# A retention scan split between VectorE and Pool, and fixed PSUM banks for the attention queries

**Profile.** One profiled execution on the slowest core, in us unless ns is written; L12 is line 12 of the kernel. 1 busy time (PEld: TensorE's weight loads), 2 busy tenths in 40 slices (PEclk: granted clock), 3 DMA queues, 4 the chain that ended last, 5 costly groups with the idle time before them and its releaser, 6 DMA issues.

```text
span 2385.5 us, 26569 instructions; the slowest of 8 cores (2376.6 to 2385.5 us)
## 1 busy us (share of the span) xinstructions
PE 1593.3 (67%) x7786; PEld 766.2 (32%) x7786; DVE 1032.5 (43%) x1623; ACT 813.5 (34%) x1428; POOL 207.9 (9%) x252
## 2 busy tenths in 40 slices
PE   0373346777889957334777789993636798547795
PEld 0241133222364425113322236442313243322242
DVE  1255423455324445542455523444443743535543
ACT  2331222756512232122376641212323522234421
POOL 3000010000011100001000001110001022010020
PEclk9786657999999978665898989996666899767897
DMA  9901482000156740006100025592107279225492
GB/s 143 152 2 20 63 110 54 18 10 18 27 63 73 87 52 7 12 5 103 27 19 9 27 32 63 75 117 78 36 11 103 36 89 148 30 43 79 49 122 51
DMA packets 222084, 134.92 MB, mean 57 GB/s; under 512 B 20028, under 2 KB 214894, under 8 KB 221880
## 3 DMA queue, kind: packets, MB, share of 16 engines
q0 software_dynamic: 198016, 110.12, 36.5%
q1 hardware_dynamic: 23928, 23.10, 3.4%
HBM read 219.83 MB, written 12.98 MB: 98 GB/s over the span
## 4 chain that ended last, share of the span: by engine, by line
PE 56%; DVE 20%; ACT 8%; issue 8%; DMA 7%; DVEq 1%; ACTq 0%; SPq 0%; POOL 0%; POOLq 0%
PE ps L284 54%; DVE arena L308 6%; ACT arena L290 6%; DVE arena L302 5%; DVE arena L293 4%; DMA sb_ws<-w_mod 2%; DVE arena L297 2%; PE ps L287 2%; DMA arena<-xin 1%; DVE arena L305 1%; ACT L290 1%; ACT sb_hT L290 1%; DVEq L153 1%; DMA arena<-s 1%; DMA sb_ws<-w_krp 1%
## 5 line engine op out<-in xcount | busy, mean ns | idle before, releaser
L290 ACT ACTIVATE arena<-ps 128x512 bf16<-128x512 f32 (+4 forms) x1070 | 569.8, 565 | 1106.3 <-PE ps L284 884.0
L284 PE MATMUL ps<-arena 128*128 128x512 bf16 (+5 forms) x1536 | 381.5, 378 | 386.8 <-DVE arena L293 291.6
L284 PE MATMUL ps<-sb_hT,sb_ws 128*128 128x512 bf16 (+2 forms) x2544 | 625.8, 398 | 5.6 <-DVE arena L302 4.5
L293 DVE TENSOR_TENSOR arena<-ps,arena 128x512 f32<-128x512 f32 (+3 forms) x348 | 236.1, 689 | 409.9 <-PE ps L284 291.5
L284 PEld LDWEIGHTS ps<-sb_hT,sb_ws 128*128 128x128 bf16 (+2 forms) x2544 | 260.1, 104 | 334.1 <-issue 77.5
L284 PEld LDWEIGHTS ps<-arena 128*128 128x128 bf16 (+3 forms) x1536 | 137.2, 109 | 630.7 <-issue 601.5
L308 DVE RECIPROCAL arena<-ps 64x512 f32<-64x512 f32 x48 | 161.0, 3355 | 180.9 <-PE ps L284 180.7
L284 PE MATMUL ps<-arena,sb_ws 128*128 128x512 bf16 (+1 forms) x672 | 161.4, 393 | 16.9 <-DVE arena L293 10.1
L287 PE MATMUL ps<-sb_ident,arena 128*128 128x128 f32 (+1 forms) x264 | 63.4, 401 | 159.9 <-DVE arena L305 73.6
L284 PE MATMUL ps<-sb_ws,sb_hT 128*128 128x256 bf16 x960 | 124.1, 300 | 59.1 <-ACT sb_hT L290 51.3
L290 ACT ACT_TABLE_LOAD x75 | 96.2, 1283 | 186.6 <-PE ps L284 164.7
(11 more groups left out here) (62 smaller groups left out, 819.1 us busy)
## 6 DMA issues: line engine op xcount, KB each, us to landing
sb_ws<-w_in POOLq DMA_DIRECT2D x100, 512.0 KB, 9.7
sb_ws<-w_mod POOLq DMA_DIRECT2D x24, 512.0 KB, 31.0
sb_ws<-w_br POOLq DMA_DIRECT2D x48, 256.0 KB, 9.0
sb_ws<-w_out POOLq DMA_DIRECT2D x16, 512.0 KB, 10.2
arena<-xin SPq DMA_DIRECT2D x12, 512.0 KB, 8.4
y<-arena SPq DMA_DIRECT2D x12, 512.0 KB, 2.7
sb_ws<-w_qu POOLq DMA_DIRECT2D x16, 288.0 KB, 15.9
sb_ws<-w_rqd POOLq DMA_DIRECT2D x8, 512.0 KB, 16.8
```

Of the source, the lines that this page charges most:

```text
L284: S.op("pe", lambda e: e.matmul(out, lhsT=lhsT, rhs=rhs, start=start, stop=stop), rd, wr)
L290: S.op("act", lambda e: e.activation(out=out, in_=in_, func=func, **kw), rd, wr)
L293: S.op("dve", lambda e: e.tensor_tensor(out=out, in0=in0, in1=in1, op=op), rd, wr)
```

**Old kernel.**

| what | before |
| --- | --- |
| time, median of 3 | 2387.46 us (lowest 2387.1) |
| profiled execution, its own time | 2387.05 us |
| its span on the slowest core (core 4) | 2385.5 us |
| PE busy / DVE / ACT / POOL | 67% / 43% / 34% / 9% |
| chain that ended last: PE / DVE / ACT / issue / DMA | 56% / 20% / 8% / 8% / 7% |
| granted TensorE clock, core 4 | 0.81 of full speed |
| reciprocals 64x512 on DVE | 48, mean 3355 ns |

**Computes.**

```python
kv = jnp.einsum('bnjhd,jh,bnjhe->nbhde', kc, zeta, vc)

def step(s, kv_n):
    return s * chunk_decay[None, :, None, None] + kv_n, s

s_final, s_before = lax.scan(step, s0.astype(dt), kv)
o_cross = jnp.einsum('bnihd,nbhde->bnihe', qc, s_before) * xi[None, None, :, :, None]
...
o_fw, s_f = retention_dir(rq, rk, rv, log_g[0], s0f)
o_bw, s_b = retention_dir(rq[:, ::-1], rk[:, ::-1], rv[:, ::-1], log_g[1], s0b)
o_r = head_norm(o_fw + o_bw[:, ::-1]).reshape(B, T, RET_W)
...
s = jnp.einsum('bqhd,bkhd->bhqk', qn, k_nope) + jnp.einsum('bqhd,bkd->bhqk', qr, k_rope)
p = jax.nn.softmax(s.astype(jnp.float32) * scale, axis=-1).astype(v.dtype)
return jnp.einsum('bhqk,bkhd->bqhd', p, v)
```

**Change tried.** The scan's decay and keep factors are multiplied once per head into `dk`. The forward scan stays on VectorE with one operation a chunk, the backward scan goes to Pool with two operations a chunk; Pool takes its chunk products from `KVs`, a copy in SBUF that ScalarE makes of the lower half of banks 6 and 7. The masked states `Sin` are made afterwards, by one VectorE product for each direction. The two directions of `R` and `Sin` are tracked separately. In the attention, the query projections get banks 4 and 5 for good, and `nb()` there rotates over banks 0 to 3.

```diff
     def nb():
-        i = st["rot"]
-        st["rot"] = (i + 1) % 6
+        i = st["rot"] % st.get("nrot", 6)
+        st["rot"] = i + 1
         return i
...
+    def pool_ts(out, in0, s1, op0, rd, wr):
+        S.op("pool", lambda e: e.tensor_scalar(out=out, in0=in0, scalar1=s1, scalar2=None, op0=op0), rd, wr)
+
+    def pool_tt(out, in0, in1, op, rd, wr):
+        S.op("pool", lambda e: e.tensor_tensor(out=out, in0=in0, in1=in1, op=op), rd, wr)
...
                 R, RB = aget([128, NC + 2, 128], F32, "R")
+                RBB = Buf("Rb")
...
                 Sin, SIN = aget([128, NC, 128], F32, "Sin")
+                SINB = Buf("Sinb")
...
+                KVs, KVSB = aget([128, NC, 128], F32, "KVs")
+                dk, DKB = aget([128, NC], F32, "dk")
+                tmpb, TMPB = aget([128, 128], F32, "tmpb")
...
                     dma(R[0:64, 0, :], D["s0"][l, 0, h], (), [RB])
-                    dma(R[64:128, NC, :], D["s0"][l, 1, h], (), [RB])
+                    dma(R[64:128, NC, :], D["s0"][l, 1, h], (), [RBB])
...
                     jf, jb = l * 8 + h, l * 8 + 4 + h
+                    ts(dk[0:64, :], keep[0:64, j, 0, 0:NC], gC[0:64, jf:jf + 1], ALU.mult, [KEEP, GC], [DKB])
+                    ts(dk[64:128, :], keep[64:128, j, 1, 0:NC], gC[64:128, jb:jb + 1], ALU.mult, [KEEP, GC], [DKB])
+                    for q4 in range(len(kvb)):
+                        act(KVs[64:128, q4 * 4:(q4 + 1) * 4, :], bank(kvb[q4])[64:128, :].rearrange("p (c e) -> p c e", c=4),
+                            AF.Copy, [PSB[kvb[q4]]], [KVSB])
                     for n in range(NC):
                         b = kvb[n // 4]
-                        ts(Sin[0:64, n, :], R[0:64, n, :], keep[0:64, j, 0, n:n + 1], ALU.mult, [RB, KEEP], [SIN])
-                        stt(R[0:64, n + 1, :], Sin[0:64, n, :], gC[0:64, jf:jf + 1], bank(b)[0:64, (n % 4) * 128:(n % 4 + 1) * 128],
-                            ALU.mult, ALU.add, [SIN, GC, PSB[b]], [RB])
+                        stt(R[0:64, n + 1, :], R[0:64, n, :], dk[0:64, n:n + 1], bank(b)[0:64, (n % 4) * 128:(n % 4 + 1) * 128],
+                            ALU.mult, ALU.add, [RB, DKB, PSB[b]], [RB])
                     for n in range(NC - 1, -1, -1):
-                        b = kvb[n // 4]
-                        ts(Sin[64:128, n, :], R[64:128, n + 1, :], keep[64:128, j, 1, n:n + 1], ALU.mult, [RB, KEEP], [SIN])
-                        stt(R[64:128, n, :], Sin[64:128, n, :], gC[64:128, jb:jb + 1], bank(b)[64:128, (n % 4) * 128:(n % 4 + 1) * 128],
-                            ALU.mult, ALU.add, [SIN, GC, PSB[b]], [RB])
-                    rsum(srs, Sin, [SIN], [SRS])
+                        pool_ts(tmpb[64:128, :], R[64:128, n + 1, :], dk[64:128, n:n + 1], ALU.mult, [RBB, DKB], [TMPB])
+                        pool_tt(R[64:128, n, :], tmpb[64:128, :], KVs[64:128, n, :], ALU.add, [TMPB, KVSB], [RBB])
+                    tt(Sin[0:64], R[0:64, 0:NC, :], keep[0:64, j, 0, 0:NC].unsqueeze(2).broadcast_to([64, NC, 128]), ALU.mult,
+                       [RB, KEEP], [SIN])
+                    tt(Sin[64:128], R[64:128, 1:NC + 1, :], keep[64:128, j, 1, 0:NC].unsqueeze(2).broadcast_to([64, NC, 128]), ALU.mult,
+                       [RBB, KEEP], [SINB])
+                    rsum(srs, Sin, [SIN, SINB], [SRS])
...
-                    tt(Sc, Sin, srs.unsqueeze(2).broadcast_to([128, NC, 128]), ALU.add, [SIN, SRS], [SCB])
+                    tt(Sc, Sin, srs.unsqueeze(2).broadcast_to([128, NC, 128]), ALU.add, [SIN, SINB, SRS], [SCB])
...
-                    bA = nb()
+                    bA = 4
...
-                    bB = nb()
+                    bB = 5
...
                 bc = 0
+                st["nrot"] = 4
                 for hg in range(2):
...
+                st["nrot"] = 6
```

More of the change, by code:

```diff
@@ L466, in body @@
                 R, RB = aget([128, NC + 2, 128], F32, "R")
+                RBB = Buf("Rb")
+                RBB.r = dict(RB.r)
+                st["pbufs"].append(RBB)
                 Sin, SIN = aget([128, NC, 128], F32, "Sin")
+                SINB = Buf("Sinb")
+                SINB.r = dict(SIN.r)
+                st["pbufs"].append(SINB)
                 Scs = [aget([128, NC, 128], BF16, f"Sc{i}") for i in range(2)]
                 srs, SRS = aget([128, NC], F32, "srs")
+                KVs, KVSB = aget([128, NC, 128], F32, "KVs")
+                dk, DKB = aget([128, NC], F32, "dk")
+                tmpb, TMPB = aget([128, 128], F32, "tmpb")
                 AT = [aget([128, 512], BF16, f"AT{i}") for i in range(2)]
@@ L544, in stage_a @@
                     dma(D["o_ret"][l, SLOT0[j]:SLOT0[j] + ns, h, 64:128, :].rearrange("s p e -> p s e"),
-                        R[64:128, 0:NC, :].rearrange("p (s two) e -> p s two e", two=2)[:, :, 0, :], [RB], ())
+                        R[64:128, 0:NC, :].rearrange("p (s two) e -> p s two e", two=2)[:, :, 0, :], [RBB], ())
                 def stage_b(h):
```

**Effect.** Change in run time: -2.5%.

The changed kernel takes 2327.84 us (median of 10 runs, lowest 2324.0) against 2387.28 us in the same rounds before; the ratio is 0.9747, with a 95% interval of 0.9736 to 0.9759. The forecast was 2307 us with a range of 2260 to 2370 us: the direction and the range held, and the gain was 59 us where 80 us had been forecast. Three of the ten runs of each kernel were slow ones, by some 2% or more, and the ratio goes by the others.

What follows compares the result with a forecast made beforehand. TensorE was taken to set the pace in both changed places, standing idle for VectorE; 2387 us less 70 us (attention) and 10 us (retention) gave about 2307 us, range 2260 to 2370 us.

Steps and rivals of the forecast that it cites:

- The attention's term: Attention: fixed banks 4 and 5 end TensorE's wait for VectorE; 55 us of waiting plus 15 us of slowed-clock matmuls, 70 us.
- the 55 us: Attention: the part of the score matmuls' 59.5 us wait for VectorE that was counted as saved.
- Retention's term: Retention's exposed heads: backward scan on Pool at 1.3 us a step shortens TensorE's idle time, worth 10 us.
- The break-even of about 1.5 us a step: Retention scan: Pool's time per step at which moving the backward scan neither gains nor loses.
- The estimate of 1.2 us a step: Retention scan on Pool: step time estimated from the skill's 1.96 ratio for a two-input add, near the 1.3 us taken.
- The way to not faster: Retention: Pool's dependent steps take 2.5 us, eating the attention's gain, about 2390 us; within 2% 0.25, slower 0.09.

**Why the prediction was right in the end and wrong in its parts.**

**The main cause, outright.** The kernel became faster because TensorE no longer stops in the attention for a PSUM bank that VectorE has not emptied. With the bank assignment alone, and the old scan, the kernel took 2330.8 us; with the scan split alone it took 2385.7 us; the whole change took 2327.8 us, and the kernel before 2387 to 2391 us. The bank of a query projection is read by the rope products, which stood on VectorE behind a 3.36 us reciprocal. In the rotation over six banks that same bank was soon due for a score, and since TensorE works in order, everything behind that score stood too. With the rope products put ahead of the reciprocal and the six banks kept, the kernel took 2340.9 us, so it is this order, and not the number of score banks, that cost all but some 10 us of the time. Those 10 us lie in the two short layers, where the turned order makes the value matmuls wait 12.7 us for VectorE.

**The attention's term, forecast 70 us: right, somewhat too large (59.1 us measured).** It had 55 us for the wait and 15 us for matmuls that run at a slower clock after each stop. Stretches from the first to the last reciprocal of an attention stage, two long ones and the first short one, before and then after, show both (length; busy time and instructions of PE, PEld, DVE, ACT and POOL; granted clock; DMA share; GB/s). The line ahead of them is TensorE's wait for VectorE's products in the first stretch (us in all, times, longest):

```profile
PE ps L284 <- DVE arena L293: 21.7, 11, 2.6
...
438.33:631.91 193.58, 151.08 (x560) 52.84 (x559) 101.94 (x100) 129.92 (x239) 5.30 (x6) 0.92 0.06 17
...
1191.45:1385.01 193.56, 152.17 (x560) 53.59 (x559) 101.94 (x99) 129.89 (x239) 5.30 (x6) 0.91 0.06 17
...
1848.87:1910.29 61.42, 44.46 (x145) 15.23 (x144) 45.95 (x43) 31.49 (x53) 4.14 (x5) 0.85 0.25 35
```

```profile
PE ps L284 <- DVE arena L293: 1.3, 1, 1.3
...
435.56:599.43 163.87, 142.08 (x560) 47.19 (x559) 101.94 (x99) 125.15 (x239) 5.30 (x6) 0.96 0.07 20
...
1155.36:1319.56 164.20, 142.31 (x560) 47.14 (x559) 101.94 (x100) 125.26 (x239) 5.30 (x6) 0.96 0.08 20
...
1786.38:1847.39 61.01, 41.11 (x142) 14.11 (x141) 45.96 (x44) 31.59 (x53) 4.14 (x5) 0.86 0.26 35
```

In the first long stretch TensorE's wait for VectorE's products fell from 21.7 to 1.3 us, and its busy time from 151.1 to 142.1 us for the same 560 matmuls, while the granted clock rose from 0.92 to 0.96 of full speed, that is, more of the stretch lay at the higher of its two levels (1.2 and 2.4 GHz): 20.4 + 9.0 = 29.4 us, of 29.7 us gained. A clock of 0.92 means that about 16% of the stretch, 31 us, lay at the lower level, and 0.96 that about 8%, 13 us, did; half of the difference, an estimate from the two digits of the rows, is about 9 us. The clock's part, 9.0 + 9.9 = 18.9 us less busy time in the two long stages, was sized well (15 us).

The mis-sized term was the 55 us, nearly all of the 59.5 us of waiting, counted as gain: 21.7 + 21.5 = 43.2 us of it lay in the two long stretches, where 20.4 + 20.2 = 40.6 us were gained. Another 9.6 us lay in the short stretches, and the rest ahead of the first reciprocal of each stage; there less waiting bought next to nothing. The short stretch hardly differs, 61.4 and 61.0 us. Four of the seven gaps between its reciprocals are 7.0 and 5.0 us in both kernels, which is VectorE's own work with no idle time (3.36 + 0.68 + 0.69 us and small gaps, with or without the rope products), and another bank does not shorten that; what the first gap gained (9.8 to 8.6 us) was given back at the change to the second group of heads (17.5 to 18.5 us).

**Retention's term, forecast 10 us of gain: about 2 us.** The four retention stages together became 1.7 us shorter, and with the scan split alone the kernel was 5 us faster (a ratio of 0.9952 to 0.9995). The step was to set 13.8 us of scan on VectorE against 0.6 us for the copy, eight Pool steps of 1.3 us, and 1.2 us for one more product: 1.6 us better per long head, and about even in a short one. Each part was a little off, and all to the same side. The lines are, before, a long head's last chunk products, the start of its sums and TensorE's wait in a short head, and after, the wait in the same short head:

```profile
231.01 0.94 PE L284 MATMUL ps<-arena 128*128 128x128 bf16 x12
...
244.58 1.22 DVE L311 TENSOR_REDUCE arena<-arena 128x8 f32<-128x1024 f32 x1
...
1763.69 1.01 PE L284 MATMUL ps<-arena 128*128 128x128 bf16 x8 [8.69 <-DVE arena L293]
```

```profile
1700.12 1.01 PE L284 MATMUL ps<-arena 128*128 128x128 bf16 x8 [10.50 <-DVE arena L293]
```

The exposed scan before was not 13.8 us but 12.63 us, because its first steps ran while TensorE still made the chunk products (these end at 231.95 us, the scan's last step at 244.55 us, and the sums begin at 244.58 us). After, the first Pool addition starts 1.42 us behind the last chunk product, since ScalarE has to end an activation and then make two copies; the eight steps, from the first addition to the end of the last, take 10.84 us, or 1.36 us each; the product and the gaps around it add 1.43 us: 13.69 us. So the exposed head lost 1 us, by 17.38 us of waiting against 16.43 us, instead of winning 1.6 us. A short head lost 1.8 us (10.50 us of waiting against 8.69 us): there the one copy stood on ScalarE behind 1.28 us of loading a table and an activation, and the first Pool addition came 2.24 us behind the last chunk product, where the forecast had 0.6 us. Some of that came back with the first two heads of a long layer, whose scans stand one behind the other while TensorE waits: 6.35 + 17.54 = 23.9 us after, 2.25 + 2.98 + 20.62 = 25.9 us before.

**Where the scan's gain went.** VectorE was relieved of 4.6 us of work in a head of eight chunks (its busy time in the four heads of a layer fell from 87.7 to 69.4 us) and of 52 us over the kernel, and hardly any of it came to TensorE, since VectorE then waited 6.67 us in a head for Pool: the two directions run side by side, and the longer of them counts. With the backward direction on VectorE too, in the new form of one operation a chunk, TensorE's wait in a long head was 13.13 us instead of 17.38 us and the kernel took 2280.0 us. The shorter form was worth a good deal; handing half of it to Pool took that away.

**The price of Pool.** The break-even of about 1.5 us a step was right in kind, and at the measured 1.36 us a long head should have won about 1 us; with the other terms as measured the break-even is (12.63 - 1.42 - 1.43) / 8 = 1.22 us. A Pool step is 0.60 us for the product and 0.45 us for the addition, and each waits 0.15 to 0.17 us for the one before; VectorE had 0.28 and 0.35 us for its product and its multiply-add of the same shape. The Trainium skill, "GPSIMD Engine Reference", section 3.1, measures an addition of 2048 elements at 1.96 times VectorE's time. At 128 elements the traces have 451 ns for Pool's addition, against 347 ns of VectorE's multiply-add (1.3 times) and 291 ns of VectorE's own two-input product of 128 columns (1.55 times), so for these short instructions the ratio is smaller, and the measurement decides. Pool's product with one input is the dearer of its two, 0.60 against 0.28 us. The estimate of 1.2 us a step from that ratio, (0.28 + 0.35) x 1.96, was near the 1.36 us in part by luck: it put the two operations too high (they take 1.05 us) and left out the waits between them.

**The way to not faster** was Pool steps of 2.5 us that eat up the attention's gain. They took 1.36 us, and it did not happen.

**What to carry to other kernels.**

Before handing out PSUM banks in rotation, see which reader empties each one last and what stands ahead of that reader on its engine: here one bank whose reader stood behind a long instruction stopped TensorE for all that followed, and a bank set apart, or the short instructions put ahead of the long one, gave the time back without any less work. When half of a dependent chain goes to another engine, compare the chain that is left as the longer one, from the last input to the first use, with the copies that the other engine needs; here the fused form on one engine beat the split over two by some 48 us.

**What the runs showed of the hardware that had not been expected.**

A Pool instruction can be held up by a VectorE instruction that has nothing to do with it. Pool's product of 64x128 takes 0.60 us, but the one that met VectorE's 64x1024 product of two SBUF tensors took 1.39 us: VectorE's ran from 232.29 to 233.62 us, Pool's from 232.71 to 234.10 us, so it ended 0.48 us behind VectorE's. The same happened at 174.27, 192.28 and 273.35 us, once in each head of this layer; in a short head, beside a 64x512 product, Pool's took 0.89 us. VectorE's scan steps, which read one of their tensors from PSUM, left Pool's times as they were. The Trainium skill, "SBUF — State Buffer", section "SBUF: two separate sides", says that a VectorE instruction with two SBUF inputs and a GpSimd instruction that reads SBUF exclude each other from a shared pair of ports for a whole instruction, and that the one that comes second waits. The trace agrees, with 0.79 us lost in a long head. The masked states of the forward half, moved to where Pool still works, thus made the longer chain longer still.
